# Prologue of a two-layer decoder step: parameter loads, first modulation and first weight halves in another order

### What is the reference?

```python
def rms_norm(x, g):
    return x * lax.rsqrt(jnp.mean(x * x, axis=-1, keepdims=True) + EPS) * g

def ada_modulation(c, w, b):
    m = jax.nn.silu(c) @ w + b
    return jnp.split(m[:, None, :], N_MOD, axis=-1)

def layer_forward(x, c, ...):
    sh1, sc1, g1, sh2, sc2, g2, sh3, sc3, g3 = ada_modulation(c, w['w_ada'], w['b_ada'])
    h = rms_norm(x, w['norm_ffn1']) * (1.0 + sc1) + sh1
    x = x + 0.5 * g1 * swiglu(h, w['w_ffn1_in'], w['w_ffn1_out'])
    ...
```

### What does the change do?

The parameters of layer 0 are loaded from GpSimd's queue at the start, under a semaphore of their own, instead of from ScalarE's. On TensorE pair 0 is turned ahead of the sum of squares, pair 1 after tiles 4 and 5 as before, and the parameters are turned (into bank 3 instead of 7) ahead of pair 2. On ScalarE pair 0 is copied ahead of the root, high half 0 is made ahead of the modulation and high half 1 between its two halves. On VectorE the four products x * rstd are made ahead of the parameters and the modulation, and low halves 0 and 1 are placed inside `normed`, after the first and after the third pair of chunks.

```diff
-        def load_params(q, l):
+        def load_params(q, l, loaded):
...
-                q.dma_start(dst, src).then_inc(params_loaded, 16)
+                q.dma_start(dst, src).then_inc(loaded, 16)
...
                         if l == 0:
+                            load_params(pool, 0, params_first)
                             pool.memset(wlru[:, :, :, :], 0.0).then_inc(lru_zeroed, 1)
...
-                        def params_turn(la):
+                        def params_turn(la, bk):
-                            pe.wait_ge(params_loaded, 16 * N_PARAM * (la + 1))
+                            pe.wait_ge(params_loaded if la else params_first, 16 * N_PARAM * max(la, 1))
...
                             for a in range(4):
                                 ada_ring(0, a, a, 4 + a // 2)
+                            ada_turn(0, 0, ada_rows, 7, 0)
                             for k in range(KD):
                                 sum_squares(0, k)
-                            params_turn(0)
-                            pe.wait_ge(par_taken, 1)
-                            ada_turn(0, 0, ada_rows, 7, 0)
                             for a in range(4, 6):
                                 ada_ring(0, a, a, 4)
                             ada_turn(0, 1, ada_rows, 7, 0)
                             for a in range(6, 8):
                                 ada_ring(0, a, a, 5)
+                            pe.wait_ge(x_copied, 4)
+                            params_turn(0, 3)
                             ada_turn(0, 2, ada_rows, 7, 0)
                             ada_turn(0, 3, ada_rows, 7, 0)
...
                             o.go(f(hT[0:NQ, 4:8, 0:256], hT[0:NQ, 0:4, 0:256], ACT.Silu), c_ready)
-                            load_params(ac, 0)
                             ac.preload_act_table_set("sqrt_and_others")
...
+                            ada_copy(0, 0, ada_rows, 4)
                             norm_root(0)
-                            for p in range(4):
+                            for p in range(1, 4):
                                 ada_copy(0, p, ada_rows, 4 + p % 2)
-                            modulate(0)
-                            for n in range(HI):
+                            high(0, 0)
+                            ac.wait_ge(mod_scaled, 1)
+                            modulate(0, range(4))
+                            high(0, 1)
+                            modulate(0, range(4, KD))
+                            for n in range(2, HI):
                                 high(0, n)
...
+                        def factored(i, k):
+
+                            dst = hT if i == 1 else h_low
+                            go(v.tensor_tensor(dst[:, k:k + 2], xT[:, k:k + 2], rstd.unsqueeze(1).to_broadcast([P, 2, T]), MUL), xn_ready)
+
                         def normed(i):
...
                                 if k < KD:
-                                    go(v.tensor_tensor(dst[:, k:k + 2], xT[:, k:k + 2], rstd.unsqueeze(1).to_broadcast([P, 2, T]), MUL), xn_ready)
-                                    o.settle()
+                                    if i or l:
+                                        factored(i, k)
+                                        o.settle()
...
+                                if i == l == 0 and k in (0, 4):
+                                    low(0, k // 4)
...
-                            take_params(0)
                             norm_factor(0)
+                            for k in range(0, KD, 2):
+                                factored(0, k)
+                            take_params(0, 3)
                             ada_mod(0, 0, 16, 7, 4)
                             modulation(0)
-                            o.settle()
+                            o.tell(mod_scaled)
                             normed(0)
-                            for i in range(HI):
+                            for i in range(2, HI):
                                 low(0, i)
```

More of the change, by code:

```diff
@@ L352, in trunk @@
         slot_loaded = [sem(f"slot_loaded{i}") for i in range(RING)]
+        params_first = sem("params_first")
         params_loaded = sem("params_loaded")
@@ L375, in trunk @@
         c_ready = sem("c_ready")
+        mod_scaled = sem("mod_scaled")
         ada_used = sem("ada_used")
@@ L622, in _ @@
                             if l + 1 < depth and n == tile_of(l, T_FFN[1]) + 5:
-                                load_params(sp, l + 1)
+                                load_params(sp, l + 1, params_loaded)
                             j = n - tile_of(l, T_FFN[1]) - 7
@@ L754, in ada_turn @@
                             ins.then_inc(ada_turned, 1)
-                        def params_turn(la):
-                            pe.wait_ge(params_loaded, 16 * N_PARAM * (la + 1))
-                            pe.transpose(bank[7][:, 0:72], bada_rows[0:72], c("ident", 72)[:, 0:72])
-                            pe.transpose(bank[7][:, 72:72 + NROW], par_rows[0:NROW], c("ident", NROW)[:, 0:NROW]).then_inc(par_turned, 1)
+                        def params_turn(la, bk):
+                            pe.wait_ge(params_loaded if la else params_first, 16 * N_PARAM * max(la, 1))
+                            pe.transpose(bank[bk][:, 0:72], bada_rows[0:72], c("ident", 72)[:, 0:72])
+                            pe.transpose(bank[bk][:, 72:72 + NROW], par_rows[0:NROW], c("ident", NROW)[:, 0:NROW]).then_inc(par_turned, 1)
                         def sum_squares(i, k):
@@ L840, in ffn @@
                                     if t == 3:
-                                        params_turn(l + 1)
+                                        params_turn(l + 1, 7)
                                     if t == 4:
@@ L1391, in norm_root, with modulate @@
                             o.go(f(rstd, bank[6][:, 0:T], ACT.Sqrt, bias=eps, scale=1.0 / D), root_ready)
-                        def modulate(i):
+                        def modulate(i, ks=range(KD)):
                             dst = hT if i == 1 else h_low
-                            for k in range(KD):
+                            for k in ks:
                                 if k % 2 == 0:
@@ L1710, in ffn @@
                                 if w == 1 and l + 1 < depth and j == 8:
-                                    take_params(l + 1)
+                                    take_params(l + 1, 7)
                             act_part(KF - 1)
@@ L1751, in magnitude, with take_params @@
                             do(v.tensor_tensor(sp[1][:, lo:hi], sp[1][:, lo:hi], sp[0][:, lo:hi], ALU.max))
-                        def take_params(la):
+                        def take_params(la, bk):
                             ve.wait_ge(par_turned, la + 1)
-                            go(v.tensor_copy(bada[:, :], bank[7][:, 0:72]))
-                            do(v.tensor_copy(par[:, :], bank[7][:, 72:72 + NROW]), par_taken)
+                            go(v.tensor_copy(bada[:, :], bank[bk][:, 0:72]))
+                            do(v.tensor_copy(par[:, :], bank[bk][:, 72:72 + NROW]), par_taken)
                         def small_logits():
```

### What did one profiled run look like?

How to read it: one execution, slowest core, us unless ns; L and a number is a source line. 1 busy time by engine, 2 the same in 40 slices (tenths; PEclk the granted TensorE clock), 3 DMA queues, 4 the chain that set the end, 5 groups by cost and what they waited for, 6 DMA issues and landing times.

```text
span 1966.2 us, 28925 instructions
## 1 busy us (share of the span) xinstructions
PE 1773.0 (90%) x12084; PEld 1482.2 (75%) x12084; DVE 904.7 (46%) x1642; ACT 611.5 (31%) x831; POOL 187.7 (10%) x336
## 2 busy tenths in 40 slices
PE   4799989999768988999989998989987689899998
PEld 3799987776534567999979998967755355599998
DVE  2443343475576224434453332436756642444443
ACT  2433331033321324333343332311423133243331
POOL 0000002610034000000000000063002220000000
PEclk8899999999777889999989999999987689999999
DMA  9466455432011562655546555463310128335442
GB/s 312 143 214 195 145 179 156 147 96 67 3 50 37 176 215 66 214 193 182 161 129 193 193 193 167 149 183 92 103 33 22 43 71 270 115 99 159 144 157 69
DMA packets 260314, 272.06 MB, mean 138 GB/s; under 512 B 10860, under 2 KB 255058, under 8 KB 260184
## 3 DMA queue, kind: packets, MB, share of 16 engines
q1 hardware_dynamic: 247308, 250.50, 40.0%
q0 software_dynamic: 12000, 19.63, 3.9%
q10 hardware_dynamic: 876, 0.09, 0.0%
HBM read 264.68 MB, written 5.50 MB: 137 GB/s over the span
## 4 chain that ended last, share of the span: by engine, by line
PE 80%; DVE 12%; ACT 3%; DMA 2%; SPq 1%; issue 1%; DVEq 0%; ACTq 0%
PE bank L805 15%; PE bank L807 15%; PE bank L806 15%; PE bank L906 9%; PE bank L1342 4%; PE bank L734 3%; PE bank L1031 3%; PE bank L1213 2%; PE bank L752 1%; PE bank L765 1%; DMA ring<-in_w_ada_dram 1%; DVE big L1912 1%; DMA ring<-in_w_ffn_out_dram 1%; DVE big L1992 1%; PE bank L1256 1%
## 5 line engine op out<-in xcount | busy, mean ns | idle before, releaser
L807 PE MATMUL bank<-hT_r,ring_r 128*128 128x320 f32 x1408 | 437.9, 311 | 0.0
L807 PEld LDWEIGHTS bank<-hT_r,ring_r 128*128 128x128 f32 x1408 | 267.8, 190 | 0.0
L805 PE MATMUL bank<-hT_r,lat_pages_r 128*128 128x320 f32 x704 | 220.6, 313 | 14.0 <-DVE gates_r L1683 13.9
L1666 DVE TENSOR_TENSOR ring_r<-ring,lat_pages_r 128x2048 fp32r<-128x2048 f32 (+1 forms) x68 | 151.3, 2229 | 172.1 <-ACT lat_pages_r L1373 172.1
L807 PE MATMUL bank<-big_r,ring_r 128*128 128x320 f32 x704 | 218.8, 311 | 0.0
L806 PE MATMUL bank<-gates_r,lat_pages_r 128*128 128x320 f32 x704 | 218.8, 311 | 0.0
L906 PE MATMUL bank<-hT,ring 128*128 128x320 f32 x736 | 208.7, 443 | 7.5 <-DVE hT L1679 7.5
L906 PEld LDWEIGHTS bank<-hT,ring 128*128 128x128 f32 x736 | 142.4, 195 | 66.4 <-issue 11.2
L1373 ACT ACTIVATE lat_pages_r<-ring 128x2048 fp32r<-128x2048 f32 (+1 forms) x68 | 126.5, 1861 | 150.9 <-DMA ring<-in_w_ffn_out_dram 66.7
L805 PEld LDWEIGHTS bank<-hT_r,lat_pages_r 128*128 128x128 f32 x704 | 133.6, 190 | 22.6 <-issue 20.0
L1414 ACT ACTIVATE sq<-bank 128x320 f32<-128x320 f32 x88 | 38.2, 435 | 309.1 <-PE bank L807 309.1
(11 more groups left out here) (521 smaller groups left out, 3132.0 us busy)
## 6 DMA issues: line engine op xcount, KB each, us to landing
ring<-in_w_ffn_in_dram SPq DMA_DIRECT2D x88, 1024.0 KB, 5.4
ring<-in_w_ada_dram SPq DMA_DIRECT2D x40, 1024.0 KB, 6.6
sqk<-in_w_ada_dram SPq DMA_DIRECT2D x32, 1024.0 KB, 7.6
ring<-in_w_ffn_out_dram SPq DMA_DIRECT2D x32, 1024.0 KB, 5.5
ring<-in_w_in_dram SPq DMA_DIRECT2D x20, 1024.0 KB, 5.4
ring<-in_w_ffn_out_dram SPq DMA_DIRECT2D x16, 768.0 KB, 6.0
lat_pages<-in_cache_mla_latent_dram POOLq DMA_DIRECT2D x128, 64.0 KB, 2.1
ring<-in_w_out_dram SPq DMA_DIRECT2D x8, 1024.0 KB, 11.2
```

The lines of the kernel that those rows point to most:

```text
L805: mm(out, w_h, x_h, start=start, stop=False)
L807: return mm(out, w_l, x_h, start=False, stop=stop)
L1666: go(v.tensor_tensor(slot_r(n, nk, 256), slot(n, nk, 256), w_hi_r[(w * FT + i) % HI][:, 0:nk].bitcast(F32), ALU.subtract), w_low)
```

### What were the times without the change?

| | |
|---|---|
| median of 3 runs | 1974.93 us (1968.76 to 1982.86) |
| the profiled execution | 1967.89 us, span 1966.2 us |
| mean granted TensorE clock | 0.926 |
| TensorE busy | 1773.0 us (90%) |
| VectorE busy | 904.7 us (46%) |
| ScalarE busy | 611.5 us (31%) |
| GpSimd busy | 187.7 us (10%) |
| chain that ended last, by engine | PE 80%, DVE 12%, ACT 3%, DMA 2% |
| TensorE busy, 0 to 44 us of the span | 24.5 us |
| TensorE busy, 44 to 60 us | 0.85 us |
| TensorE busy, 60 to 200 us | 140 us of 140 |

### Did it help?

The edit hardly moved the run time (-0.48%).

| | before | changed |
|---|---|---|
| median | 1974.68 us (20 runs, 1968.03 to 1983.2) | 1963.33 us (20 runs, 1958.95 to 1974.55) |
| ratio | | 0.9952, 95% interval 0.9939 to 0.9965 |
| the profiled execution | 1967.89 us, span 1966.2 | 1969.59 us, span 1967.9 |
| modulation ready | 44.06 us | 44.50 us |
| first product of the SwiGLU starts | 59.15 us | 53.03 us |

What follows compares the result with a forecast made beforehand. TensorE was taken to bound the kernel, busy nearly all the time, with only the prologue's idle stretch to win. The time before, 1974.9 us, minus 7.2 for the earlier first product gave about 1967.5 us, range 1957.0 to 1976.0.

Steps and rivals of the forecast that it cites:

- the main mechanism: Prologue: TensorE's 16.00 us idle stretch shrinks, its first product starts 7.2 us earlier, and the rest only moves with it.
- Modulation ready 0.3 us earlier: Prologue, VectorE's factors and offsets for h: complete at about 43.8 us, 0.3 earlier, so hardly moved.
- First product at 51.9 us: TensorE's first SwiGLU product: starts when low half 1 ends, at about 51.9 us instead of 59.15.
- Its start at half clock stays: TensorE's first SwiGLU product: still begins at half clock, since TensorE has idled some 9 us.
- The parameters in time: GpSimd's queue in the prologue: 35 transfers at 0.66 us take 23 us, before they are wanted at about 39 us.
- The case feared for the slower side: GpSimd's parameter transfers finish serially, 2.1 us each, landing near 74 us; kernel about 2001 us; slower by over 1%: chance 0.04.
- 7.2 us saved: Whole kernel: the first product's earlier start, 51.9 instead of 59.15 us, saves 7.2 us, all on the path.

### Why was the prediction right, and where its steps missed?

The forecast was about 1967.5 us, 7.2 less than before, in a range of 1957 to 1976, and no change over 1%. Measured were 1963.33 us and a ratio of 0.9952: 9.5 us less, 7 to 12 by the interval. Direction, range and the main mechanism held; some steps missed, and 1 to 3 us of the measured gain are not explained.

**The main cause.** "Modulation ready" is the moment at which VectorE has finished the factors and offsets for h, the input of the first SwiGLU; the "wait" runs from there to TensorE's first product. That product starts at 53.03 us instead of 59.15, because the wait fell from 15.09 to 8.53 us. The rest of the kernel moves with this start: in one execution with the parameter transfers put back on ScalarE's queue, whose clock followed the pattern of the kernel before, everything behind the first load of states took the same time to 0.05 us. Making the first two weight halves ahead of and between the modulation is the larger part: with them put back the wait is 13.91 us and the kernel keeps a ratio of only 0.9990; alone on the kernel before they cut the wait to 10.71 and give 0.9963. Making the four products x * rstd ahead is worth another 2.25 us: with them put back the wait is 10.78 and the ratio 0.9980. The two parts help each other. Without the halves the rest of the change takes only 1.18 us off the wait (15.09 to 13.91), since a product matters more where low half 0 stands in front of it on VectorE.

**Modulation ready 0.3 us earlier: wrong in sign.** It was ready 0.44 us later, at 44.50. The forecast put the turn of pair 0 ahead of the sums of squares at 1 us and left the sums at 6.00; they took 1.88 and 6.91. Behind it is the clock. Over the sums the kernel before had a granted clock of 0.74; with the turn in front, the stretch from the turn to the last sum had 0.62, that is, more of it at the 1.2 GHz level. Eight matmuls of 9 columns now stood between those of w_ada and the sums. Counted from its fall ahead of the sums, the granted clock stayed at 0.50 for 10.2 us in each of the five executions with this turn in front, and for 6.8 us in each of the three with it behind. In four further executions with the turn in front the sums took 6.15, 7.04, 7.35 and 7.47 us; in the three with it behind they took 6.00, 6.38 and 6.40. With the turn alone put behind the sums the modulation was ready at 42.81 us. The Trainium skill, page "TensorE: Matmul & The Clock Gate", Part 1, says that the clock is set by how busy the array has been recently and has two levels; the traces here agree, with 0.50 granted after the idle stretch and 1.00 in the middle of the SwiGLU.

**First product at 51.9 us: 1.1 us too early.** 0.7 of it is the modulation. The other 0.4 is that from the modulation on 8.1 us were forecast and 8.52 or 8.53 taken in each of the four profiles with the full placement of halves and products. The forecast let the first two pairs of h take 3.9 us; they took 4.2, and in them ScalarE waited 0.53 us for VectorE, which was making low half 0. Another 0.1 us lies between the end of low half 1 (52.92) and TensorE's start.

**"Its start at half clock stays": held, with a varying length.** The records became short 4.7 us after the start in the changed kernel and 5.2 us after it in the kernel before; in the profiles of the six other runs it was 3.3 us three times, 4.9 twice and 5.2 once. The matmuls follow each other by 0.27 us before the clock rises and by 0.15 after, so half a microsecond less at the low level is worth 0.24 us: TensorE's next start after an idle stretch (5.4 us long in both kernels) comes 6.36 us earlier, at 258.73 instead of 265.09, and not 6.12. Behind that start the clock rises sooner too. At GpSimd's first load of states the gain is 6.64 us.

**The parameters in time: held.** 35 transfers from GpSimd's queue were issued by 18.96 us, at about 0.5 us each where 0.66 had been forecast, and TensorE turned them at 40.59 without waiting. The case feared for the slower side, each transfer finishing only after the one before it, parameters landing near 74 us and 2001 us in all, did not come up: most landed 5 to 6.4 us after their issue, longer than the 2.1 us supposed, but they overlapped. With the transfers back on ScalarE the wait was the same 8.53 us: ScalarE's freed time was not on the path.

**7.2 us saved, or 9.5.** The traces show 6.6 us from the start. In the execution whose clock followed the pattern of the kernel before, the whole gain was the one of the start (5.85 us at the first load of states, 5.9 in the span). In the five kernels with one part put back or one part alone, the ratio gives a gain within 1.3 us of what the trace shows at that load. But the changed kernel's two ratios, 0.9952 and 0.9934, lie below the 0.9966 that 6.6 us would give, and both intervals exclude it, the first by a hair. The means of all executions, 1964.8 us of 26 against 1972.9 us of 71 on several chips, differ by 8.0 us, with +-1.9, which still holds 6.6. No trace shows where 1 to 3 us more would come from: none of the eight has less time behind the first load of states than the 1683.8 us of the kernel before. The listed mean clocks do not show it either. They are 0.9253 for the 26 and 0.9242 for the 51 of the kernel before that have one, but a shorter idle stretch at the low level raises the mean by itself: the two executions with the same pattern behind the start list 0.927 and 0.926. Whether the new start, the chips or the draw of executions makes the excess stays open.

### What carries over to other kernels?

When the bottleneck engine waits once for a chain over two helpers, list what of that chain does not need the late input (here weight splitting and x * rstd) and place it before the input; then interleave the rest so that only what the first instructions want stands in front. Measure such a step at a mark inside the trace, from the input's arrival to the engine's start, since that repeated to 0.01 us where whole runs scattered by 15. Moving work ahead on the bottleneck engine is not free even if its own time is small: here the early turn of pair 0 was forecast as neutral, and with it back behind the sums the modulation was ready 1.69 us sooner.

### What was not expected of the hardware?

Two executions of kernels that run the same work in the mixers of layer 0 differ by 4.5 us in one stretch of 150 us, with a granted clock of 0.74 against 0.76, and by 8.3 us from the first load of states to the end. So a part of the 15 us scatter between executions of one kernel is TensorE's clock: in the executions of the kernel before that list it, all at a mean clock of 0.926 took at most 1972.03 us, and all at 0.921 or below took 1976.98 us or more. A software-queue transfer of a few small rows cost GpSimd 0.48 to 0.67 us, no more at the start, with the weight queue busy, than later. Its landing did take longer there: the last, of 2 KB, landed 6.4 us after its issue, while the median of the 128 transfers of 64 KB from the latent cache was 2.1 us.
